# Hybrid decoder block on eight cores: norms of q and k kept as per-token scalars, the delta rule's RMS moved off ScalarE, and a new order of the attention tiles

## The chip, the cores and the metric

The kernel runs on all 8 cores of one Trainium2 chip. Each core takes two of the 16 sequences and runs the same program on them, one sequence after the other; the cores exchange nothing. The metric is the device time in microseconds of the slowest core. A core has TensorE (PE), VectorE (DVE), ScalarE (ACT), GpSimd (POOL) and SyncE (SP), each with its own queue of instructions, worked off in order; a wait holds up everything behind it in the same queue.

## The reference, cut to what matters

One decoder layer. After an RMSNorm, one projection feeds two mixers side by side: a native sparse attention (compressed, selected and windowed branch, 8 heads) and a gated delta rule (4 heads of 128, chunks of 64 tokens). Their outputs are normed, projected and added to x; a SwiGLU follows.

```python
def l2norm(x):
    return x * lax.rsqrt(jnp.sum(x * x, axis=-1, keepdims=True) + RMS_EPS)

def gated_delta_rule(q, k, v, g, beta):
    ...
    q = chunks(q) * (Dk ** -0.5)
    ...
    kb = k * beta[..., None]
    a = jnp.where(strict, jnp.einsum('nbhcd,nbhed->nbhce', kb, k) * decay, 0.0)
    tmat = lax.linalg.triangular_solve(a + eye, jnp.broadcast_to(eye, a.shape), left_side=True,
                                       lower=True, unit_diagonal=True)
    u = tmat @ (v * beta[..., None])
    w = tmat @ (kb * jnp.exp(gc)[..., None])
    qk = jnp.where(incl, jnp.einsum('nbhcd,nbhed->nbhce', q, k) * decay, 0.0)
    def step(S, xs):
        ...
        v_new = u_i - w_i @ S
        o = (q_i * jnp.exp(gc_i)[..., None]) @ S + qk_i @ v_new
        S = S * jnp.exp(g_last)[..., None] + jnp.einsum('bhck,bhcv->bhkv', k_i * jnp.exp(g_last - gc_i)[..., None], v_new)
        return S, o

def gdn_mixer(qkv, z, b, a, conv_w, a_log, dt_bias, norm_g):
    ...
    qkv = jax.nn.silu(causal_depthwise_conv(qkv, conv_w)).astype(jnp.float32)
    ...
    q = l2norm(q.reshape(B, T, GDN_HEADS, GDN_HEAD_DIM))
    k = l2norm(k.reshape(B, T, GDN_HEADS, GDN_HEAD_DIM))
    ...
    o = gated_delta_rule(q, k, v, g, beta)
    o = rmsnorm(o, norm_g) * jax.nn.silu(z.reshape(B, T, GDN_HEADS, GDN_HEAD_DIM).astype(jnp.float32))
    return o.reshape(B, T, GDN_WIDTH).astype(z.dtype)
```

The norm of q is a factor per token and head of the output o, and an RMSNorm over the same 128 columns follows. The norm of k is a factor per token that can be moved into beta and into the rows of the triangular matrix.

## The kernel before, in words

For each of its two sequences a core runs six stages, with a barrier of all engines between them: `norm`, `proj` (the attention's projections), `gproj` (projections of the delta rule, with convolution, silu and the norms of q and k), the mixers (attention and delta rule together), `out`, `ffn`.

**gproj.** 64 tiles of 128 features by 512 tokens: 32 of q and k, 16 of v, 16 of z. For a tile PE does 8 matmuls into one of 6 banks of PSUM (`pe_gproj`); ACT copies it to `xbuf` and, scaled, to `acc` (`copy_x`); DVE adds three taps of the convolution into `acc` (three instructions, each waiting for the one before); ACT takes the silu into `gq`. On ACT the two copies of tile n+1 come before the silu of tile n. `xbuf` and `acc` have two buffers. After the 64 tiles stands a tail of 32 steps over the tiles of q and k: POOL squares (`sqb`), PE sums over the partitions with a matrix of ones, ACT takes Ln and Exp (`lnb`), and DVE multiplies the tile of `gq` by the result.

**Mixers.** The attention works on score tiles of 128 keys by up to 512 queries, 576 in a sequence: PE makes the scores in a bank of `STB`, ACT takes Exp into a buffer of `PT`, PE multiplies by V into a bank of `OUTB`; at the end of each head and branch DVE reads that bank out. A list of steps (`nsa_schedule`) sets the order, the same for every engine: two lanes of heads and branches taken in turn, three output banks, and values two tiles behind the scores. The four tiles of the compressed branch (one for each head, for the group that comes next) stand together at the start of each of the eight parts. The delta rule works on 16 tiles of 128 tokens, in 17 periods of 11 slots: in a period PE, ACT, DVE and POOL prepare tile i (`pre`) and scan tile i-1 (`scan`), a step a slot, through three rotating banks (`RECB`). `mixers` puts the attention's tiles between these steps in every queue. Late in a period the output tile `ofin` is normed: ACT squares it head by head with a sum, then Ln and Exp into `gs`; POOL multiplies (`onb`); PE transposes it (step `OT`, slot 10); DVE multiplies into `zT` (`mix`). At four places ACT likewise takes the squares of 512 columns of attention output (`onsa`) for the attention's RMS, all four at once.

## Time and profile before

| | |
|---|---|
| time, median of 3 runs | 3060.32 us (3045.93 to 3255.68) |
| the profiled execution | 3043.03 us; span of its slowest core 3041.5 us |
| busy share: PE, DVE, ACT, POOL | 80%, 49%, 48%, 21% |
| chain that ended last | PE 57%, DVE 18%, issue 10%, ACT 9%, DMA 4% |
| granted clock of TensorE, cores | 0.889 to 0.894 |
| gproj with its tail, first sequence | 182.3 to 386.5 us of the span |
| mixers, first sequence | 386.5 to 982 us |
| mixers, second sequence | 1895 to 2491 us |

The page was taken on the slowest of the eight cores. Its busy share is an average over stages with different limits: in `ffn` PE is busy nearly without a gap, in the tail of gproj it does almost nothing, and in the mixers no engine is full. The stages are therefore read one by one. The second sequence repeats the first with the same lengths within 1 us a stage.

### The profile page before, as it was taken

How to read it: one execution, taken by the hardware profiler on the slowest of the kernel's cores; microseconds unless marked ns; L12 is line 12 of the kernel's file. 1: busy time of each engine (PE TensorE's matmuls, PEld its weight loads, DVE VectorE, ACT ScalarE, POOL GpSimd, SP SyncE). 2: the span in 40 equal slices, each digit the busy share in tenths (PEclk: the TensorE clock that was granted, in tenths of full speed). 3: DMA queues.
4: the chain of work that ended last, by engine and by line, in shares of the span. 5: the costliest groups of instructions: out<-in, count | busy, mean ns of one | idle time of the engine just before them, and what ended most of it. 6: DMA issues, size and time to landing. Idle time of an engine off the chain costs nothing.

```text
span 3041.5 us, 53568 instructions; the slowest of 8 cores (3025.9 to 3041.5 us)
## 1 busy us (share of the span) xinstructions
...
## 2 busy tenths in 40 slices
...
GB/s 202 1 15 25 4 5 2 6 8 5 5 5 19 242 115 111 100 87 60 90 185 1 18 25 1 5 5 5 5 5 5 5 54 220 122 95 117 77 51 95
DMA packets 65693, 167.55 MB, mean 55 GB/s; under 512 B 8976, under 2 KB 9104, under 8 KB 64656
## 3 DMA queue, kind: packets, MB, share of 16 engines
...
q14 instruction: 120, 0.98, 0.1%
...
## 4 chain that ended last, share of the span: by engine, by line
PE 57%; DVE 18%; issue 10%; ACT 9%; DMA 4%; DVEq 1%; POOL 1%; ACTq 0%; SPq 0%; POOLq 0%
PE ps L385 55%; DVE s_gacc L399 5%; ACT s_PT L388 3%; DMA s_xt<-x 2%; ACT s_junk L388 2%; ACT s_glnb L388 1%; DMA s_oxt<-x 1%; DVE s_gq L391 1%; DVE s_sm L391 1%; DVE s_gM L391 1%; DVE s_Sst L391 1%; DVEq L58 1%; DVE s_gSbf L391 1%; DVE s_gY L1198 1%; DVE s_impsum L391 1%
## 5 line engine op out<-in xcount | busy, mean ns | idle before, releaser
L388 ACT ACTIVATE s_PT<-ps 128x512 bf16<-128x512 f32 (+3 forms) x1152 | 541.2, 498 | 242.3 <-PE ps L385 230.2
L385 PE MATMUL ps<-s_hT,s_fwgu 128*128 128x512 bf16 x2816 | 612.1, 381 | 4.0 <-DVE s_hT L391 4.0
L385 PE MATMUL ps<-s_QK 96*128 96x512 bf16 (+3 forms) x1088 | 396.0, 369 | 138.0 <-ACT s_PT L388 130.6
L385 PEld LDWEIGHTS ps<-s_hT,s_fwgu 128*128 128x128 bf16 x2816 | 276.3, 98 | 339.1 <-issue 9.4
L391 DVE TENSOR_TENSOR s_factT<-ps,s_fsgt 128x512 bf16<-128x512 f32 x176 | 121.7, 691 | 486.5 <-PE ps L385 472.7
L388 ACT ACTIVATE s_fsgt<-ps 128x512 bf16<-128x512 f32 x176 | 105.1, 597 | 484.7 <-PE ps L385 484.7
L385 PE MATMUL ps<-s_Vtok,s_PT 128*128 128x65 bf16 x3296 | 302.1, 205 | 31.3 <-DVE s_onsa L391 24.2
L385 PE MATMUL ps<-s_fwd,s_factT 128*128 128x512 bf16 x1408 | 304.5, 379 | 0.0
L385 PEld LDWEIGHTS ps<-s_Vtok,s_PT 128*128 128x128 bf16 x3296 | 237.2, 107 | 140.8 <-issue 80.5
L385 PE MATMUL ps<-s_hT,s_gwb 128*128 128x512 bf16 x1024 | 240.3, 388 | 24.4 <-ACT s_gacc L388 18.5
L399 DVE SCALAR_TENSOR_TENSOR s_gacc<-s_gxbuf,s_convw,s_gacc 128x512 f32<-128x512 f32 x288 | 214.8, 765 | 35.4 <-ACT s_gacc L388 13.8
L385 PEld LDWEIGHTS ps<-s_fwd,s_factT 128*128 128x128 bf16 x1408 | 137.8, 98 | 166.1
L1362 POOL DMA_DIRECT2D s_fwgu<-wg x88 | 46.9, 533 | 762.5 <-PE ps L385 758.2
L385 PEld LDWEIGHTS ps<-s_QK 96*128 96x128 bf16 x1088 | 113.8, 105 | 187.6 <-issue 174.6
L385 PE MATMUL ps<-s_cbf 128*128 128x128 bf16 (+1 forms) x768 | 197.2, 257 | 0.0
L391 POOL TENSOR_TENSOR s_onsa<-s_onsa,s_tmpo 128x256 f32<-128x256 f32 x128 | 92.5, 723 | 490.0 <-DVE s_tmpo L391 489.7
L385 PEld LDWEIGHTS ps<-s_hT,s_gwb 128*128 128x128 bf16 x1024 | 98.1, 100 | 151.8 <-issue 52.0
L388 ACT ACTIVATE s_fjunk<-s_fx3t 128x1024 bf16<-128x1024 f32 x32 | 33.8, 1057 | 255.2 <-DVE s_fx3t L391 255.2
L391 DVE TENSOR_TENSOR s_gM<-ps,s_gM 128x512 bf16<-128x512 f32 x160 | 109.8, 687 | 40.4 <-PE ps L385 37.4
L511 PE MATMUL ps<-s_cbf,s_hn 128*128 128x128 bf16 x256 | 32.4, 306 | 114.7 <-DVE s_hn L395 114.7
L385 PE MATMUL ps<-s_wqk,s_hT 128*128 128x512 bf16 x512 | 119.1, 387 | 3.8 <-DVE s_hT L391 2.0
L391 DVE TENSOR_TENSOR s_fx3t<-ps,s_fx2t 128x512 f32<-128x512 f32 x64 | 44.2, 691 | 158.4 <-PE ps L385 158.4
...
## 6 DMA issues: line engine op xcount, KB each, us to landing
...
```

Source lines behind the costliest of these rows:

```text
L58: e.wait_ge(self.sem, v)
L385: return e.matmul(out, lhsT, rhs, start=start, stop=stop, skip_group_check=skip)
L388: return e.activation(out=out, in_=in_, func=func, **kw)
L391: return e.tensor_tensor(out=out, in0=in0, in1=in1, op=op)
L399: return e.scalar_tensor_tensor(out=out, in0=in0, scalar=scalar, in1=in1, op0=op0, op1=op1)
L511: t = e.transpose(psb[6 + i % 2][:, k * 128:(k + 1) * 128], n_hn[i % 2][:, k * 128:(k + 1) * 128], ident)
L1198: e.tensor_copy(out=Y[1 - l % 2][:], in_=v4(rec_bank(f"Y{l}", i))).then_inc(*r_dve.up((f"Y{l}", s, i)))
L1362: e.dma_start(out=wgu[rg][:], in_=wg_d[u % NFC]).then_inc(*wgu_in[rg].up((s, u), 16))
```

## The change

1. **Norms.** `gq` keeps q and k as they come from the silu. ACT squares each of the 32 tiles right behind its silu; PE sums with the squares as weights and a single column of ones as moving operand, four matmuls of one column a tile, all into columns of bank 5 (so five banks are left for the projection). The tail of 32 steps is gone. In its place stand two instructions of ACT (Ln, Exp) and six of DVE over 64 values a partition, which give `rk`, `rk2` and `epsq` and scale `beta_all`, `nbeta` and `bg_all`. The factor of q goes into the epsilon of the output's RMS.
2. **RMS off ScalarE.** The squares of `ofin` are taken by POOL (`osq`), summed by DVE (`tensor_reduce`), and POOL adds the epsilon and raises to the power of -0.5. For the attention's RMS the four squares stay on ACT but stand two tiles apart, and POOL does the power.
3. **The delta rule's last step later.** The transposition `OT` of tile i-1 and its `mix` move from slot 10 of its own period to slot 3 of the next.
4. **Attention tiles.** One lane in place of two; three score banks and two output banks in place of two and three; values three tiles behind the scores (`LAG`), five buffers of `PT`; the compressed branch's four tiles stand four positions apart.

```diff
-    for items in ([(0, 1), (1, 2), (2, 1), (3, 2)], [(0, 2), (1, 1), (2, 2), (3, 1)]):
+    for items in ([(h, br) for h in range(4) for br in (1, 2)],):
-NOB = 3
+NOB = 2
+LAG = 3
+NPT = LAG + 2
+        if plan:
+            for h, tile in enumerate(tiles):
+                plan.insert(4 * h, tile)
-            if len(late) > 2:
+            if len(late) > LAG:
-            if k > 0 and k % 2 == 0 and m == 8:
+            if k > 0 and k % 2 == 0 and m in (6, 8, 10, 12):
+                steps.append(("sq", k // 2 - 1, m // 2 - 3))
+            if k > 0 and k % 2 == 0 and m == 14:
                 steps.append(("rms", k // 2 - 1))
...
-        for it in range(32):
-            src = gq[:, it // 4, (it % 4) * 512:(it % 4 + 1) * 512]
-            g_act.wait_ge(e, ("silu", s, it))
-            if it >= 2:
-                g_pe.wait_ge(e, ("sumsq", s, it - 2))
-            tt(e, sqb[it % 2][:], src, src, ALU.mult).then_inc(*g_pool.up(("sq", s, it)))
...
+        def sums(n):
+            g_act.wait_ge(e, ("sq", s, n))
+            for i4 in range(4):
+                col = ((n % 4) * 4 + i4) * 8 + n // 4
+                m_ = mm(e, ps[5][:, col:col + 1], sqb[n % 2][:, i4 * 128:(i4 + 1) * 128], ones_bf[:, 0:1], True, True)
+            m_.then_inc(*g_pe.up(("sumsq", s, n)))
-                if n >= 6:
-                    g_act.wait_ge(e, ("x", s, n - 6))
+                if n >= 5:
+                    g_act.wait_ge(e, ("x", s, n - 5))
+                if 3 <= n < 35:
+                    sums(n - 3)
...
                 act(e, gq[:, cg, tb * 512:(tb + 1) * 512], acc[b][:], AF.Silu).then_inc(*g_act.up(("silu", s, n)))
+                if n >= 2:
+                    g_pe.wait_ge(e, ("sumsq", s, n - 2))
+                g_act.wait_ge(e)
+                act(e, sqb[b][:], gq[:, cg, tb * 512:(tb + 1) * 512], AF.Square).then_inc(*g_act.up(("sq", s, n)))
-        for it in range(32):
...
-            act(e, lnb[b][:], ps[it % 6][:], AF.Ln, bias=eps_ap).then_inc(*g_act.up(("ln", s, it)))
-            g_act.wait_ge(e)
-            act(e, lnb[b][:], lnb[b][:], AF.Exp, scale=-0.5).then_inc(*g_act.up(("rs", s, it)))
+        g_dve.wait_ge(e, ("kss", s))
+        act(e, rk[:], rk2[:], AF.Ln).then_inc(*g_act.up("ln"))
+        g_act.wait_ge(e)
+        act(e, rk[:], rk[:], AF.Exp, scale=-0.5).then_inc(*g_act.up(("rk", s)))
...
-            tt(e, src, src, lnb[it % 2][:], ALU.mult).then_inc(*g_dve.up(("l2", s, it)))
...
+        ts(e, rk2[:], ss[:, :, 4:8], EPS, None, ALU.add).then_inc(*g_dve.up(("kss", s)))
+        ts(e, epsq[:], ss[:, :, 0:4], EPS, EPS * 128 * 128, ALU.add, ALU.mult).then_inc(*g_dve.up("epsq"))
+        g_act.wait_ge(e, ("rk", s))
+        e.reciprocal(out=rk2[:], in_=rk2[:]).then_inc(*g_dve.up("rk2"))
+        tt(e, beta_all[:], beta_all[:], rk[:], ALU.mult).then_inc(*g_dve.up("betak"))
+        for per_token in (nbeta, bg_all):
+            tt(e, per_token[:], per_token[:], rk2[:].rearrange("p a b -> p (a b)"), ALU.mult).then_inc(*g_dve.up(("folded", s)))
...
-    STB = [0, 1]
-    OUTB = [2, 3, 4]
+    STB = [0, 1, 2]
+    OUTB = [3, 4]
-    SCAN_STEPS = [["V0"], ["O0"], ["D0"], [], ["V1"], ["O1"], ["D1"], ["OQ"], [], [], ["OT"]]
+    SCAN_STEPS = [["V0"], ["O0"], ["D0"], [], ["V1"], ["O1"], ["D1"], ["OQ"], [], [], []]
+            if slot == 3 and period >= 2:
+                REC_ORDER.append(("OT", period - 2))
...
-        for h in range(4):
-            r_act.wait_ge(e)
-            act(e, junk3[:], ofin[:, h, :], AF.Square, accum_out=gs[k][:, h:h + 1]).then_inc(*r_act.up("sq"))
-        r_act.wait_ge(e)
-        act(e, gs[k][:, 4:8], gs[k][:, 0:4], AF.Ln, bias=eps128_ap, scale=1.0 / 128).then_inc(*r_act.up("ln"))
-        r_act.wait_ge(e)
-        act(e, gs[k][:, 4:8], gs[k][:, 4:8], AF.Exp, scale=-0.5).then_inc(*r_act.up(("rstd", s, i)))
...
+        r_pool.wait_ge(e, ("osq", s, i))
+        e.tensor_reduce(out=st_[:, 0:4], in_=osq[:], axis=AX.X, op=ALU.add).then_inc(*r_dve.up(("ssq", s, i)))
...
+        r_dve.wait_ge(e, ("ofin", s, i))
+        tt(e, osq[:], ofin[:], ofin[:], ALU.mult).then_inc(*r_pool.up(("osq", s, i)))
+        yield
+        yield
+        r_dve.wait_ge(e, ("ssq", s, i))
+        r_pool.wait_ge(e)
+        tt(e, gs[k][:, 4:8], gs[k][:, 0:4], epsq[:, i, :], ALU.add).then_inc(*r_pool.up("ms"))
+        r_pool.wait_ge(e)
+        tt(e, gs[k][:, 4:8], gs[k][:, 4:8], cst[:, 5:6].to_broadcast([128, 4]), ALU.pow).then_inc(*r_pool.up(("rstd", s, i)))
```

**The order on ACT in gproj.** The queue of ACT, tiles of q and k, before (`gxbuf` and `gacc` are the two copies, `gq` the silu):

```order
L388 ACTIVATE s_gq<-s_gacc_117 128x512
L388 ACTIVATE s_gxbuf_115<-ps 128x512
L388 ACTIVATE s_gacc_117<-ps,s_convw 128x512
L388 ACTIVATE s_gq<-s_gacc_118 128x512
L388 ACTIVATE s_gxbuf_116<-ps 128x512
L388 ACTIVATE s_gacc_118<-ps,s_convw 128x512
```

and of the change:

```order
L398 ACTIVATE s_gq<-s_gacc_120 128x512
L398 ACTIVATE s_gsqb_124<-s_gq 128x512
L398 ACTIVATE s_gxbuf_118<-ps 128x512
L398 ACTIVATE s_gacc_120<-ps,s_convw 128x512
L398 ACTIVATE s_gq<-s_gacc_121 128x512
L398 ACTIVATE s_gsqb_125<-s_gq 128x512
L398 ACTIVATE s_gxbuf_119<-ps 128x512
L398 ACTIVATE s_gacc_121<-ps,s_convw 128x512
```

A fourth instruction of 512 columns stands in each tile's round, between the silu and the copies of a later tile.

**The order on ACT at the delta rule's RMS.** The queue of ACT in the sixth period of the mixers, before, from the last copy of the inversion (`gX`) to the copy `gwTn` (`s_PT` are the attention's Exp):

```order
L388 ACTIVATE s_gX_153<-ps 128x512
L388 ACTIVATE s_PT_127<-ps 128x512
L388 ACTIVATE s_junk_141,s_gs_144<-s_gofin 128x128 x4
L388 ACTIVATE s_gs_144<-s_gs_144,s_cst 128x4
L388 ACTIVATE s_gs_144<-s_gs_144 128x4
L388 ACTIVATE s_PT_128<-ps 128x512
L388 ACTIVATE s_PT_125<-ps 128x512
L388 ACTIVATE s_PT_126<-ps 128x128
L388 ACTIVATE s_PT_127<-ps 128x512
L388 ACTIVATE s_PT_128<-ps 128x256
L388 ACTIVATE s_gwTn_167<-ps 128x512
```

and the same stretch of the change:

```order
L398 ACTIVATE s_gX_155<-ps 128x512
L398 ACTIVATE s_PT_130<-ps 128x512
L398 ACTIVATE s_PT_126<-ps 128x512
L398 ACTIVATE s_PT_127<-ps 128x512
L398 ACTIVATE s_PT_128<-ps 128x512
L398 ACTIVATE s_PT_129<-ps 128x512
L398 ACTIVATE s_junk_142,s_fst<-s_onsa_132 128x512
L398 ACTIVATE s_gwTn_169<-ps 128x512
```

The six instructions on `gofin` and `gs` are gone; between two tiles of Exp stands one square of the attention's RMS.

**The order on PE at the compressed branch.** The queue of PE in the second period of scan, before (`s_kcT` are scores of the compressed branch, `s_vca` its values, `s_Vtok` values of the others; `s_g...` belongs to the delta rule):

```order
L385 MATMUL ps<-s_QK,s_kcT_72 128x512
L385 MATMUL ps<-s_cbf 128x512
L385 MATMUL ps<-s_vca_74,s_PT_126 128x97 x4
L385 MATMUL ps<-s_QK 128x512
L385 MATMUL ps<-s_cbf 128x128
L385 MATMUL ps<-s_vca_74,s_PT_127 128x97 x4
L385 MATMUL ps<-s_gvnew,s_gkdd_162 128x128 x4
L385 MATMUL ps<-s_QK 128x512
L385 MATMUL ps<-s_cbf 128x128
L385 MATMUL ps<-s_vca_74,s_PT_128 128x97 x4
```

and of the change:

```order
L395 MATMUL ps<-s_vca_77,s_PT_126 128x97 x4
L395 MATMUL ps<-s_gq 128x128 x4
L1136 MATMUL ps<-s_cbf,s_gq 128x128 x4
L395 MATMUL ps<-s_QK,s_kcT_75 128x512
L395 MATMUL ps<-s_cbf 128x512
L395 MATMUL ps<-s_Vtok,s_PT_127 128x65 x4
L395 MATMUL ps<-s_QK 128x128
L395 MATMUL ps<-s_cbf 128x128
L395 MATMUL ps<-s_Vtok,s_PT_128 128x65 x3
```

Where three products with `s_vca` followed each other within a few rows, each with its own output bank to be read out by DVE, tiles of the other branches now stand between them.

## Rows read from the trace of the kernel before

**Rows 1.** Windows, two stages: us, then busy (instructions) per engine, clock, DMA

```profile
337.00:387.00 50.00, 17.91 (x34) 3.47 (x35) 36.78 (x32) 43.21 (x66) 42.07 (x32) 0.55 0.00 1
387.00:982.00 595.00, 429.08 (x4928) 312.33 (x4926) 363.43 (x820) 400.65 (x952) 170.61 (x186) 0.84 0.03 5
```

**Rows 2.** Timeline of gproj: start, us, engine, line, operation, count [idle before <-releaser]

```profile
219.28 15.84 DVE L399 SCALAR_TENSOR_TENSOR s_gacc<-s_gxbuf,s_convw,s_gacc 128x512 f32<-128x512 f32 x20
...
221.82 0.63 ACT L388 ACTIVATE s_gq<-s_gacc 128x512 bf16<-128x512 f32 x1 [0.67 <-DVE s_gacc L399]
...
222.36 0.58 ACT L388 ACTIVATE s_gxbuf<-ps 128x512 f32<-128x512 f32 x1
...
222.84 0.68 ACT L388 ACTIVATE s_gacc<-ps,s_convw 128x512 f32<-128x512 f32 x1
```

**Rows 3.** Timeline, gproj of the first sequence, where POOL's first squares run

```profile
303.56 4.68 DVE L399 SCALAR_TENSOR_TENSOR s_gacc<-s_gxbuf,s_convw,s_gacc 128x512 f32<-128x512 f32 x3
...
304.78 2.04 POOL L391 TENSOR_TENSOR s_gsqb<-s_gq 128x512 bf16<-128x512 bf16 x2
```

**Rows 4.** Timeline, the tail's start on ACT and the mixers' first matmul

```profile
338.21 1.28 ACT L388 ACT_TABLE_LOAD   x1 [0.99 <-PE ps L385]
...
339.51 0.69 ACT L388 ACTIVATE s_glnb<-ps,s_cst 128x512 f32<-128x512 f32 x1
...
340.29 0.63 ACT L388 ACTIVATE s_glnb<-s_glnb 128x512 f32<-128x512 f32 x1
...
386.56 1.44 PE L385 MATMUL ps<-s_gsp,s_cbf 128*128 128x512 bf16 x3 [6.12 <-DVE s_gq L391]
```

**Rows 5.** Timeline of ACT in ffn: a square behind a silu

```profile
1223.16 1.06 ACT L388 ACTIVATE s_fjunk<-s_fx3t 128x1024 bf16<-128x1024 f32 x1 [11.42 <-DVE s_fx3t L391]
...
1224.38 1.28 ACT L388 ACT_TABLE_LOAD   x1
```

**Rows 6.** Timeline of the mixers, all engines, at one RMS of the delta rule

```profile
615.24 0.17 DVE L391 TENSOR_TENSOR s_sm<-s_sm,s_gat 128x4 f32<-128x4 f32 x1
615.35 0.32 ACT L388 ACTIVATE s_junk<-s_gofin 128x128 bf16<-128x128 f32 x1
...
617.84 1.37 ACT L388 ACTIVATE s_PT<-ps 128x512 bf16<-128x512 f32 x3
...
618.13 1.04 POOL L391 TENSOR_TENSOR s_gonb<-s_gofin,s_gs 128x512 bf16<-128x512 f32 x1 [0.97 <-ACT s_gs L388]
...
618.56 0.22 PE L385 MATMUL ps<-s_QK 96*128 96x128 bf16 x1 [1.50 <-ACT s_PT L388]
618.57 0.62 DVE L391 TENSOR_TENSOR s_sm<-s_sm,s_gat 128x4 f32<-128x4 f32 x1
```

**Rows 7.** Waits, mixers of the first sequence: who <- whom: us, times, longest

```profile
ACT s_PT L388 <- PE ps L385: 114.9, 195, 11.8
...
PE ps L385 <- ACT s_PT L388: 69.1, 110, 2.3
...
DVE s_zT L399 <- PE ps L1274: 47.1, 12, 5.6
...
DVE s_gX L391 <- POOL s_gEA L391: 40.5, 9, 5.8
...
PE ps L385 <- DVE s_onsa L391: 16.7, 14, 2.6
PE ps L385 <- DVE s_Sst L391: 15.6, 18, 2.5
...
PE ps L1274 <- POOL s_gonb L391: 9.4, 4, 5.6
```

**Rows 8.** Windows, the 35 us of the mixers in which PE issued most

```profile
632.00:667.00 35.00, 27.64 (x365) 20.71 (x365) 22.73 (x41) 26.44 (x63) 13.01 (x15) 0.95 0.01 2
```

**Rows 9.** Groups by line, mixers of the first sequence: busy, mean ns | idle before

```profile
L391 DVE TENSOR_TENSOR s_sm<-s_sm,s_gat 128x4 f32<-128x4 f32 x96 | 25.5, 266 | 10.0
...
L388 ACT ACTIVATE s_junk<-s_onsa 128x512 bf16<-128x512 f32 x16 | 10.1, 629 | 4.9 <-POOL s_onsa L391 3.5
```

More of the change, by code:

```diff
@@ L1 @@
 import contextlib
+import math
 import numpy as np
@@ L118, in nsa_schedule @@
         half = len(tiles) + len(plan) // 2
-        for m, (k_, item) in enumerate(tiles + plan):
+        if plan:
+            for h, tile in enumerate(tiles):
+                plan.insert(4 * h, tile)
+        else:
+            plan = tiles
+        for m, (k_, item) in enumerate(plan):
             steps.append(("st", n, k_ // 2, k_ % 2, item))
@@ L139, in nsa_schedule @@
         values(*late.pop(0))
-    steps.append(("rms", 3))
+    steps += [("sq", 3, tq) for tq in range(4)] + [("rms", 3)]
     passing("tp", 3, 0)
@@ L225, in build_program @@
     decS = sb("decS", [128, 128], F32)
+    rk, rk2, epsq = (sb(n_, [128, NT, 4], F32) for n_ in ("rk", "rk2", "epsq"))
     eps_ap, one_ap, eps128_ap = cst[:, 0:1], cst[:, 1:2], cst[:, 4:5]
@@ L288, in build_program @@
     sqb = [al(f"sqb{i}", [128, 512], BF16) for i in range(2)]
-    lnb = [al(f"lnb{i}", [128, 512], F32) for i in range(2)]
     al = Arena(B0)
-    PT = [al(f"PT{i}", [128, 512], BF16) for i in range(4)]
+    PT = [al(f"PT{i}", [128, 512], BF16) for i in range(NPT)]
     onsa = [al(f"onsa{i}", [128, 4, 512], F32) for i in range(2)]
@@ L972, in act_attn @@
                 a_pe.wait_ge(e, ("st", s, n))
-                if n >= 4:
-                    a_pe.wait_ge(e, ("pv", s, n - 4))
-                act(e, PT[n % 4][:, c0:c1], ps[STB[n % NST]][:, c0:c1], AF.Exp, scale=0.125).then_inc(*a_act.up(("exp", s, n)))
-            elif step[0] == "rms":
-                c = step[1]
+                if n >= NPT:
+                    a_pe.wait_ge(e, ("pv", s, n - NPT))
+                act(e, PT[n % NPT][:, c0:c1], ps[STB[n % NST]][:, c0:c1], AF.Exp, scale=0.125).then_inc(*a_act.up(("exp", s, n)))
+            elif step[0] == "sq":
+                _, c, tq = step
                 a_pool.wait_ge(e, ("sum", s, c))
@@ L981, in act_attn @@
                     a_dve.wait_ge(e, ("onbf", s, c - 1))
-                for tq in range(4):
-                    a_act.wait_ge(e)
-                    act(e, junk2[:], onsa[c % 2][:, tq, :], AF.Square, accum_out=fst[:, tq:tq + 1]).then_inc(*a_act.up("sq"))
                 a_act.wait_ge(e)
-                act(e, fst[:, 4:8], fst[:, 0:4], AF.Ln, bias=eps_ap, scale=1.0 / 512).then_inc(*a_act.up("ln"))
-                a_act.wait_ge(e)
-                act(e, fst[:, 4:8], fst[:, 4:8], AF.Exp, scale=-0.5).then_inc(*a_act.up(("rstd", s, c)))
+                act(e, junk2[:], onsa[c % 2][:, tq, :], AF.Square, accum_out=fst[:, tq:tq + 1]).then_inc(*a_act.up(("sq", s, c)))
         yield
@@ L1075, in pool_attn @@
                 a_pool.at["sum", s, c] = a_pool.n
+            elif step[0] == "rms":
+                c = step[1]
+                a_act.wait_ge(e, ("sq", s, c))
+                if c:
+                    a_dve.wait_ge(e, ("onbf", s, c - 1))
+                a_pool.wait_ge(e)
+                ts(e, fst[:, 4:8], fst[:, 0:4], 1.0 / 512, EPS, ALU.mult, ALU.add).then_inc(*a_pool.up("ms"))
+                a_pool.wait_ge(e)
+                tt(e, fst[:, 4:8], fst[:, 4:8], cst[:, 5:6].to_broadcast([128, 4]), ALU.pow).then_inc(*a_pool.up(("rstd", s, c)))
         yield
@@ L1231, in pe_scan, with output_transposed @@
     def pe_scan(e, s, i):
+        def output_transposed(i):
+            b = rec_take(e, s, "OT", i)
+            r_pool.wait_ge(e, ("onb", s, i))
+            for h in range(4):
+                t = e.transpose(psb[b][:, h4(h)], onb[:, h, :], ident)
+            t.then_inc(*r_pe.up(("OT", s, i)))
         k = i % NSET
```

69 lines of the change are left out of this document (32 added, 37 removed).

## The prediction

> **What bounds the kernel now.** I read the page first, then windows cut at the stages, then the timeline inside each stage that the change touches, then the waits of the mixers. The change touches two stages of each sequence. The projection's tail (337 to 387) lasts 50 us in which PE does 34 matmuls at a clock of 0.55, nearly all of it at the lower level, 1.2 GHz, while POOL, ACT and DVE pass 32 tiles along [rows 1]. The mixers last 595 us, with PE busy 429, ACT 401, DVE 363: no engine is full, so time goes with waits of in-order queues on each other [rows 1]. ACT waits 115 us for scores and PE 69 us for Exp [rows 7]: each holds the other up. The mixers' clock is 0.84 [rows 1], a mix of both levels. All the other stages have no changed instruction; I cost them at nothing.
>
> **1. The tail goes.** ACT finishes the last tile of z at 338.21 - 0.99 = 337.22, and the mixers' first matmul starts at 386.56, released by DVE's last multiplication [rows 4]: 49.3 us a sequence. What stands there instead, in a chain: the table load, 1.28 us [rows 4], which stays because Ln comes behind a silu, then Ln, Exp and four small instructions of DVE on 64 columns. No row has these shapes here; their floor is nothing, their ceiling the 512-column rows, 0.69 + 0.63 [rows 4] and four times 15.84 / 20 = 0.79 [rows 2], 4.5 us. I take 2, below the middle, as 64 columns are an eighth. So 49.3 - 3.3 = 46.0 saved, 92.0 for two sequences. The two additions of DVE for `rk2` and `epsq` run while PE works through z and cost nothing.
>
> **2. POOL's squares go.** Where its first two ran, three taps took 4.68 us, not 3 x 0.79 = 2.4 [rows 2, 3]: 2.3 saved, 4.6 in all.
>
> **3. A square joins each of 32 rounds of ACT.** DVE sets the pace now: three taps, 2.38 us a tile. ACT's round is silu 0.54 and copy 0.48 from start to start, copy 0.68, in all 1.70, and it idles 0.67 [rows 2]. The square waits for the whole silu: 0.63 + 0.09 (the gap between Ln and Exp, 340.29 - 340.20 [rows 4]) + 0.54 in place of 0.54, so the round is 2.42. The buffers close a loop over two tiles: tile n's taps end, silu 0.16 later (221.82 against 219.28 + 2.38), round 2.42, handoff 0.09, taps of n+2 2.38: 5.05 for two, 2.53 a tile, 0.15 more than now. Times 32 and two sequences: +9.6. Bounds: 0 if the slack hides it, 0.72 x 64 = 46 if it adds in full; I take the loop. PE's four one-column matmuls a tile wait for the square of three tiles ago, queued ahead of the next projection tile. ACT needs that tile two rounds (5 us) later, and PE needs 8 matmuls, 1.7 us; even with a lead of five banks for six, nothing. Halo copies and weight loads on POOL's queue are not moved.
>
> **4. Mixers, ACT.** At one RMS ACT holds the Exp queue from 615.35 to 617.84, 2.49 us, and PE then sits 1.50 us for it [rows 6]. 16 a sequence: 24 us of PE's waits (nothing to 40, the whole block). Four blocks of the attention's RMS, 16 squares of 0.63 [rows 9], become singles; I count nothing for them.
>
> **5. Mixers, the last step.** DVE stands 47.1 us in front of `zT`, up to 5.6 at a time, and PE 9.4 for `onb` [rows 7]. Seven slots later both are done: 9.4 goes whole. Behind DVE's wait are queued the reads that free the banks and feed PE; PE's rows that name DVE are 15.6 (`Sst`) and smaller ones. Of 47.1 I take 20; bounds 0 (idle that costs nothing) and 47. What is late next: the chain abs, exp, `EA`, `X`, where DVE waits 40.5 [rows 7]; it is untouched and stays.
>
> **6. Mixers, tile order.** Compressed tiles apart: PE's 16.7 on `s_onsa` [rows 7] halves, 8 (0 to 16.7). Third score bank and lag 3: of PE's 69.1 on Exp, 45 is left after step 4; with two banks, scores n wait for Exp n-2 and ACT has one tile of 0.6 us to live on. A bank more covers a wait of about that much. I take half, 22 (0 to 45).
>
> **7. What the mixers get more of.** POOL 16 squares of `ofin` like the 1.04 of `gonb` [rows 6] and 36 tiny ones, in the slots where it waited for ACT; DVE 16 reductions, about 0.7 each, 11 us; I charge 8. Here a port matters: a DVE instruction of 0.17 took 0.62 beside POOL's 1.04 [rows 6]; over 96 of them the mean is 0.266 [rows 9], 9 us in a stage where POOL is busy 171 [rows 1]. 17 us more of POOL stretch them by 1. The Trainium skill ("SBUF — State Buffer", Who interferes with whom) states that a DVE instruction with two SBUF inputs and a GpSimd instruction that reads SBUF lock each other out for their whole length; if every new square met one, it would be 17 us a sequence, and the time 33 us above mine. The rows carry the lock but put few DVE instructions in its way: most read PSUM.
>
> Steps 4 to 7: 24 + 29 + 30 - 8 = 75 a sequence, 595 to 520, 150 in all. A cross-check from above: at the pace of the best 35 us (365 matmuls, clock 0.95 [rows 8]) the 4928 would take 473, 122 less.
>
> **Sum.** 3043 (profiled execution; span 3041.5) - 92.0 - 4.6 + 9.6 - 150 = 2806. The runs' median, 3060, is 17 above that execution and their lowest 3 above; I add 9: **2815**. Steps 1 to 3 alone are worth 87.
>
> **Rivals.** *Waits move instead of going.* Queues stay coupled, PE stops at the next neighbour, DVE (which gains work) keeps PE waiting at X, Y and M; the mixers gain 0 to 60. For it: four engines in order, and DVE already waits 40.5 for `EA`. Against: ACT's block and the two-bank loop are real stretches of one engine. At 20 a sequence: 3043 - 87 - 40 + 9 = 2925.
>
> *The best pace everywhere.* With PE rarely idle the clock is granted at 2.4 GHz nearly throughout, as in that window at 0.95, and all stretches run like it: 3043 - 87 - 244 + 9 = 2721. Against: that window has few compressed tiles and long groups.
>
> *Bank turns, on the slower side.* With two output banks in place of three, each new group (64), compressed tile (32), `sel` and `tp` (8 each), 112 a sequence, may find its bank not yet read, as DVE is held up elsewhere (5.8 us for `EA`). PE stops, the scores behind it stop, ACT starves. Its price is per turn: 0.39 us a turn (43.5 / 112) eats steps 1 to 3; from 0.6 a turn, with no other gain, the kernel is over 2% slower than 3060; at 0.9, 3043 - 87 + 202 + 9 = 3167. Against: turns are now evenly spaced, and one bank is always spare, as with two lanes on three.
>
> *It does not do what it says.* If Square needed another table than silu, each of 64 rounds would load twice, 64 x 2 x 1.28 = 164: 2979. The trace all but excludes it: in ffn a square ran behind silus without a load, which came only before Ln [rows 5].
>
> **Chances.** Forecast, mixers 60 to 100 shorter: 0.52. Waits move: 0.27. Best pace: 0.16. Bank turns: 0.04. Table loads: 0.01. The range 2725 to 2925 takes all of the first, two thirds of the second and most of the third, 0.82; it spans the mixers' 20 to 120 and steps 1 to 3 within their bounds. A measurement here tells about 2% from no change. Every case but bank turns lies under 0.98 x 3060 = 2999: faster 0.94; within 2% 0.03, slower 0.03, both from that case.
>
> **What would show it.** Step 1: a first matmul of the mixers about 3 us behind ACT's last silu of z. Step 3: a pace of 2.5 us a tile in q and k, 2.4 in v. Step 4: no Exp gap over 1 us at the RMS. Step 5: DVE's wait for PE before `zT` near nothing. Step 6: PE's waits on `s_onsa` and Exp halved. Bank turns would show as PE waiting for `s_tmpo` or `s_onsa` ahead of a group's first product. I am wrong if the mixers' length stays near 595 though these waits are gone: then the order of the delta rule's own steps sets it.

## The result, and the profile after

The changed kernel took 2840.77 us (median of 4 runs, 2834.88 to 2948.2), the kernel before 3054.04 (4 runs) beside it: ratio 0.9304, 95% interval 0.9271 to 0.9337, or 7.0% faster. The forecast was 2815, range 2725 to 2925. In some runs one group of four cores ran at a lower granted clock than the other; ratios here and below leave such runs out, while a median in us is of all runs.

The profiled execution took 2834.88 us against 3043.03, 208 less. By stage: gproj with its tail 204.2 to 161.6 us in the first sequence and 203.1 to 161.9 in the second, 84 for both; the mixers 596.3 to 532.4 and 596.7 to 532.9, 127.6 for both. (gproj is counted from its first matmul to the first of the mixers, the mixers from there to the first matmul of `out`.) The first gproj starts 4 us later, at 186.4 (182.4 before); the kernels of the experiments, unchanged up to there as well, start it between 182.8 and 186.1, so most of this is scatter of executions. The other stages kept their length.

From the page of the kernel after: span, busy time of each engine, and the chain that ended last.

```profile
span 2833.4 us, 53104 instructions; the slowest of 8 cores (2818.8 to 2833.4 us)
PE 2314.1 (82%) x17716; PEld 1308.7 (46%) x17716; DVE 1438.0 (51%) x2825; ACT 1325.6 (47%) x2751; POOL 627.4 (22%) x879
PE 61%; DVE 15%; issue 9%; ACT 6%; DMA 5%; POOL 3%; DVEq 1%; ACTq 0%; SPq 0%; POOLq 0%
```

The chain's share of ACT fell from 9 to 6%, DVE's from 18 to 15%.

**The tail's place.** Timeline of the kernel after, ACT, DVE and PE, from the last silu of z to the first matmul of the mixers (start, length, engine, line, operation; in brackets the idle time before it and who ended it):

```profile
344.11 0.60 ACT L398 ACTIVATE s_zT<-ps 128x512 bf16<-128x512 f32 x1 [1.13 <-PE ps L395]
344.73 1.28 ACT L398 ACT_TABLE_LOAD   x1
346.02 0.60 ACT L398 ACTIVATE s_rk<-s_rk 128x64 f32<-128x64 f32 x2
346.73 0.55 DVE L846 RECIPROCAL s_rk<-s_rk 128x64 f32<-128x64 f32 x1 [26.09 <-ACT s_rk L398]
...
348.07 0.81 PE L395 MATMUL ps<-s_gsp,s_cbf 128*128 128x512 bf16 x3 [4.06 <-DVE s_bg_all L401]
```

These answer to [rows 4]. From ACT's last silu (344.71) to the first matmul are 3.4 us; before they were 49.3. One table load of 1.28 us is left, and Ln with Exp on 64 columns takes 0.60 in all.

**The conv loop.** Timeline of the kernel after, gproj, two tiles on DVE and the round of ACT between them:

```profile
224.28 4.83 DVE L409 SCALAR_TENSOR_TENSOR s_gacc<-s_gxbuf,s_convw,s_gacc 128x512 f32<-128x512 f32 x6 [0.31 <-ACT s_gacc L398]
...
226.83 0.63 ACT L398 ACTIVATE s_gq<-s_gacc 128x512 bf16<-128x512 f32 x1 [0.35 <-DVE s_gacc L409]
...
227.55 0.63 ACT L398 ACTIVATE s_gsqb<-s_gq 128x512 bf16<-128x512 bf16 x1
228.09 0.58 ACT L398 ACTIVATE s_gxbuf<-ps 128x512 f32<-128x512 f32 x1
...
228.57 0.68 ACT L398 ACTIVATE s_gacc<-ps,s_convw 128x512 f32<-128x512 f32 x1
...
229.42 4.84 DVE L409 SCALAR_TENSOR_TENSOR s_gacc<-s_gxbuf,s_convw,s_gacc 128x512 f32<-128x512 f32 x6 [0.30 <-ACT s_gacc L398]
```

DVE, which ran without a gap in [rows 2], now stops 0.30 us once in two tiles, and two tiles take 229.42 - 224.28 = 5.14 us, 2.57 a tile. The square starts 0.72 behind its silu (227.55 - 226.83), as it reads what the silu wrote, and everything behind it on ACT is pushed back.

**The mixers.** Windows of the kernel after (us; busy time and count for PE, weight loads, DVE, ACT, POOL; granted clock; DMA share; GB/s): the piece with the short tail, and the mixers of the first sequence.

```profile
344.00:347.00 3.00, 0.01 (x1) 0.00 (x0) 0.27 (x1) 2.39 (x4) 0.00 (x0) 1.00 0.00 0
347.00:879.00 532.00, 391.29 (x4928) 292.28 (x4928) 372.31 (x839) 354.81 (x784) 213.04 (x242) 0.88 0.04 6
```

Against [rows 1]: the same 4928 matmuls, PE busy 391 instead of 429 at a granted clock of 0.88 instead of 0.84, and idle 141 us instead of 166. So 38 of the 63 us of this window show up as shorter busy time and only 25 as shorter waits. ACT lost 46 us of work, POOL gained 42, DVE 9.

Waits of the kernel after in the mixers, first sequence (who waited <- for whom: us in all, times, longest):

```profile
ACT s_PT L398 <- PE ps L395: 106.0, 131, 11.6
DVE s_gX L401 <- POOL s_gEA L401: 38.7, 11, 6.6
PE ps L395 <- ACT s_PT L398: 14.4, 34, 1.3
PE ps L395 <- DVE s_Sst L401: 14.1, 20, 2.2
PE ps L395 <- DVE s_gM L401: 14.1, 19, 3.5
PE ps L395 <- DVE s_gY L1221: 12.1, 4, 7.5
PE ps L395 <- DVE s_onsa L401: 10.0, 9, 2.7
PE ps L395 <- DVE s_gosb L401: 9.6, 9, 4.8
PE ps L1259 <- POOL s_gonb L401: 6.4, 1, 6.4
PE ps L395 <- DVE s_tmpo L401: 5.5, 7, 2.4
PE ps L970 <- DVE s_tmpo L401: 4.6, 1, 4.6
DVE s_zT L409 <- PE ps L1259: 3.6, 1, 3.6
```

Against [rows 7]: PE's wait for Exp went from 69.1 to 14.4 and DVE's in front of `zT` from 47.1 to 3.6. But PE waits more for the delta rule's steps on DVE: `gM` 14.1 (6.3 before), `gY` 12.1 (5.7), `gosb` 9.6 (4.9); and the output banks (`onsa`, `tmpo`) cost 20.1 where they cost 17.2. PE waited 55 us less for Exp, yet its idle time fell by only 25: about 30 were taken up by other waits, 22 of them by those just named.

### The profile page after: what moved, and what is told of

Read it like the earlier page. It is cut to its first block, busy times and chain, and to the rows that moved or that the text cites. A ratio compares the mean times of both kernels' runs of the same rounds, so it can differ in the third digit from the quotient of the medians.

```text
span 2833.4 us, 53104 instructions; the slowest of 8 cores (2818.8 to 2833.4 us)
## 1 busy us (share of the span) xinstructions
PE 2314.1 (82%) x17716; PEld 1308.7 (46%) x17716; DVE 1438.0 (51%) x2825; ACT 1325.6 (47%) x2751; POOL 627.4 (22%) x879
## 4 chain that ended last, share of the span: by engine, by line
PE 61%; DVE 15%; issue 9%; ACT 6%; DMA 5%; POOL 3%; DVEq 1%; ACTq 0%; SPq 0%; POOLq 0%
PE ps L395 59%; DMA s_xt<-x 3%; DVE s_gacc L409 2%; DMA s_oxt<-x 2%; DVE s_gM L401 1%; DVE s_sm L401 1%; ACT s_PT L398 1%; DVE s_gSbf L401 1%; DVE s_Sst L401 1%; DVEq L59 1%; ACT s_gq L398 1%; ACT s_gxbuf L398 1%; ACT s_gacc L398 1%; ACT s_junk L398 1%; DVE s_impsum L401 1%
## 5 line engine op out<-in xcount | busy, mean ns | idle before, releaser
L398 ACT ACTIVATE s_PT<-ps 128x512 bf16<-128x512 f32 (+3 forms) x1152 | 519.3, 503 | 217.8 <-PE ps L395 211.3
L395 PE MATMUL ps<-s_QK 96*128 96x512 bf16 (+3 forms) x1088 | 365.9, 348 | 27.4 <-ACT s_PT L398 25.6
L395 PE MATMUL ps<-s_Vtok,s_PT 128*128 128x65 bf16 x3296 | 285.3, 198 | 22.1 <-DVE s_onsa L401 14.0
L395 PEld LDWEIGHTS ps<-s_Vtok,s_PT 128*128 128x128 bf16 x3296 | 220.0, 101 | 125.0 <-issue 52.8
L395 PE MATMUL ps<-s_cbf 128*128 128x128 bf16 (+1 forms) x768 | 188.3, 247 | 0.0
L395 PEld LDWEIGHTS ps<-s_hT,s_gwb 128*128 128x128 bf16 x1024 | 95.3, 99 | 109.2 <-issue 14.1
```

The source lines that it names most:

```text
L395: return e.matmul(out, lhsT, rhs, start=start, stop=stop, skip_group_check=skip)
L398: return e.activation(out=out, in_=in_, func=func, **kw)
```

## The experiments

Two theories of the mixers were weighed. By the prediction's, each part takes away a wait of its own, and their worths add up. By the rival, the waits are a chain through in-order queues: what one part frees is stopped at the next neighbour, and a part counts only where the others have cleared the way.

All are written as edits of the changed kernel (`+` is the experiment's line) unless said otherwise. The diffs are shortened; `...` marks lines left out, among them waits. Lengths of stages are of the profiled execution, slowest core.

### The norms alone

The kernel before with the three functions of gproj from the change, nothing else. Shortened diff against the kernel before:

```diff
-            mm(e, ps[it % 6][:], ones_bf, sqb[it % 2][:], True, True).then_inc(*g_pe.up(("sumsq", s, it)))
...
-            tt(e, src, src, lnb[it % 2][:], ALU.mult).then_inc(*g_dve.up(("l2", s, it)))
+                act(e, sqb[b][:], gq[:, cg, tb * 512:(tb + 1) * 512], AF.Square).then_inc(*g_act.up(("sq", s, n)))
...
+        act(e, rk[:], rk2[:], AF.Ln).then_inc(*g_act.up("ln"))
```

In this kernel q's factor stays out of the output's RMS: its epsilon is a constant.

> The kernel before with part 1 alone: squares on ACT behind the silus, sums by one-column matmuls, factors folded into beta, nbeta and bg; the mixers are those of before (their epsilon is left a constant). The traces of before and after gave 43.3 us less a sequence for gproj with its tail (204.2 to 160.9) and 62 for the mixers. If the two parts are separate, this run gives 3054 - 87 = 2967, mixers 595 as before. Rival: the mixers also gained from part 1 (no cold clock at their start, unnormed q and k): then 2955 or less, with mixers under 590.

Measured: 2962.96 us, ratio 0.9749 (0.9727 to 0.9772). gproj 162.5 and 161.2 us (161.6 and 161.9 in the change), mixers 600.6 and 597.0 (596.3 and 596.7 before). The norms give 84 us in their own stage; the profiled execution is 80 us shorter. So 2.5 points of the 7.0% are the norms, and the other 4.5 come with the three parts in the mixers. The rival expectation, that the mixers too gain from the norms (under 590 us), is excluded.

### Each of the three parts undone

Three kernels, each the change with one part put back. Tile order, banks and lag as before:

```diff
-    for items in ([(h, br) for h in range(4) for br in (1, 2)],):
+    for items in ([(0, 1), (1, 2), (2, 1), (3, 2)], [(0, 2), (1, 1), (2, 2), (3, 1)]):
...
-NOB = 2
-LAG = 3
+NOB = 3
+LAG = 2
...
+        plan = tiles + plan
...
-            if k >= 0 and m == 12 + LAG and k < 7:
+            if k >= 0 and m == 7 and k < 7:
                 steps.append(("top", k + 1))
...
-    STB = [0, 1, 2]
-    OUTB = [3, 4]
+    STB = [0, 1]
+    OUTB = [2, 3, 4]
```

The change had also moved the step `top` (it picks the blocks of the selected branch for the group that comes next) from the tile numbered 7 of each part to 15; this run puts it back too.

> The changed kernel with part 4 undone: two lanes, two score banks, three output banks, lag 2, compressed tiles together. Theory A (the Exp queue: most of the mixers' 62 came from the third score bank and the lag): 40 or more a sequence come back, 2841 + 80 = 2920 or above, with PE's wait for Exp back over 40 us. Theory B (my sum: a third each from ACT's block, the last step and the order): + 50, 2890. Theory C (the last step's wait for zT was the cause): under + 20, 2860.

The delta rule's last step back in slot 10 of its own period:

```diff
-    SCAN_STEPS = [["V0"], ["O0"], ["D0"], [], ["V1"], ["O1"], ["D1"], ["OQ"], [], [], []]
+    SCAN_STEPS = [["V0"], ["O0"], ["D0"], [], ["V1"], ["O1"], ["D1"], ["OQ"], [], [], ["OT"]]
...
-                if i:
-                    output_transposed(i - 1)
...
+        output_transposed(i)
```

> The changed kernel with part 3 undone: OT and mix back in slot 10 of the same period; the RMS stays on POOL and DVE. The chain ofin, square, reduction, power, onb (1.04 + 0.68 + 1.03 + 1.04 and handoffs, over 4 us) then has three slots, 9 us. Theory A: + 10 or less, 2850. Theory B: 29 a sequence, + 58, 2900, with DVE again over 40 us in front of zT. Theory C: + 80 or more.

The RMS of the delta rule's output back on ACT (epsilon a constant; the attention's four squares stay spread out):

```diff
+        for h in range(4):
...
+            act(e, junk3[:], ofin[:, h, :], AF.Square, accum_out=gs[k][:, h:h + 1]).then_inc(*r_act.up("sq"))
...
+        act(e, gs[k][:, 4:8], gs[k][:, 0:4], AF.Ln, bias=eps128_ap, scale=1.0 / 128).then_inc(*r_act.up("ln"))
...
+        act(e, gs[k][:, 4:8], gs[k][:, 4:8], AF.Exp, scale=-0.5).then_inc(*r_act.up(("rstd", s, i)))
...
-        tt(e, osq[:], ofin[:], ofin[:], ALU.mult).then_inc(*r_pool.up(("osq", s, i)))
```

> The changed kernel with the delta rule's RMS back on ACT: four squares with sums, Ln and Exp, 2.49 us a period (the epsilon left a constant); POOL and DVE lose the square, the reduction and the power. Theory A: with three score banks and lag 3 the block hurts less, and DVE is relieved of 11 us: between - 10 and + 20, 2831 to 2861. Theory B: the block costs 24 a sequence and DVE's relief gives 8 back: + 32, 2873. If DVE is now what PE waits for (66 us of PE's waits name DVE): faster than the changed kernel.

Measured: 0.9546 (0.9529 to 0.9563) without the tile order, 0.9509 (0.9492 to 0.9526) without the late last step, 0.9517 (0.9496 to 0.9537) without the RMS. Each undone part takes away 2.1 to 2.4 points. Together that would be 6.6 points, while the mixers gave 4.5: the parts are not additive, and a part alone had to be tried. Against the theories stated beforehand, in us a sequence of the mixers: the order's 36 lies between A (40 or more) and B (25), the late step's 30 is B's 29, and the RMS's 33 is above all of them (B: 16).

### Each part alone

The norms with one part each; the edits are the ones above, two of them put back at once. The attention's spread squares stay in all three.

> Of parts 2 to 4 the order of the attention tiles alone: the delta rule's RMS is back on ACT and OT in slot 10 (part 1 and the attention's spread squares stay). Each of the three single undos gave back 30 to 36 us a sequence, 100 together, where all three are worth 66. Theory D (chained waits: a slot is as long as its slowest queue, and each part removes one of several waits that stand one behind the other, so a part is worth little while another is left): 5 to 15 a sequence over part 1 alone, ratio to before 0.965 to 0.972. Theory E (the parts are substitutes in pairs, each single one already worth 30): 0.955.

> Of parts 2 to 4 the later last step alone, order and the delta rule's RMS as before. It removes DVE's wait for zT (47 us) and PE's for onb (9) and nothing else. Theory D: 5 to 15 a sequence, 0.965 to 0.972. My sum had 29 a sequence for it: 0.956.

> Of parts 2 to 4 the delta rule's RMS on POOL and DVE alone, OT in slot 10 and the old order. The chain from ofin to onb is now 4 us or more on POOL and DVE, against 2.5 + 1.04 before, so DVE waits longer for zT: this can be worth nothing or cost. Theory D: 0 to 10 a sequence, 0.968 to 0.975. My sum had 24 - 8 = 16: 0.964.

Measured, in the order of the three texts above: 0.9548 (0.9479 to 0.9616), 0.9765 (0.972 to 0.9809), 0.9634 (0.9606 to 0.9661). Theory D, a little for each part, missed for the order, which alone gave 33 us a sequence where D had 5 to 15, and for the last step, which gave none. All eight combinations, with the mean length of the two mixers and, in the first, three waits (us):

| parts in | ratio | mixers, mean | PE on Exp | PE on `onb` | DVE before `zT` |
|---|---|---|---|---|---|
| none | 0.9749 | 598.8 | 68.5 | 7.7 | 47.3 |
| RMS | 0.9634 | 582.7 | 40.8 | 24.5 | 34.9 |
| last step | 0.9765 | 603.0 | 63.4 | 5.6 | 5.2 |
| order | 0.9548 | 565.3 | 44.6 | 6.6 | 27.4 |
| RMS, last step | 0.9546 | 568.7 | 42.0 | 6.4 | 4.1 |
| RMS, order | 0.9509 | 562.4 | 12.9 | 30.6 | 30.6 |
| last step, order | 0.9517 | 565.7 | 43.2 | 5.6 | 4.8 |
| all | 0.9304 | 532.7 | 14.4 | 6.4 | 3.6 |

(The row "none" also lacks the spread squares.) How much such a length scatters shows in two kernels further down that alter only gproj and leave the mixers as in the change: theirs lasted 535.9 and 535.4, and 532.9 and 536.0. Differences under some 4 us therefore say nothing. Three things are read from the table.

*The order* is worth 20 to 37 us whatever stands beside it. *The last step alone* is worth nothing: 603.0 against 598.8, though 42 of the 47 us that DVE waited before `zT` are gone. With the order and without the RMS it is worth nothing either (565.7 against 565.3). The waits of that kernel, mixers of the first sequence, show where it went:

```profile
DVE s_sm L1015 <- PE ps L391: 66.4, 21, 10.2
...
DVE s_gX L397 <- POOL s_gEA L397: 52.6, 10, 8.2
...
PE ps L1254 <- POOL s_gonb L397: 5.6, 1, 5.6
DVE s_zT L405 <- PE ps L1254: 5.2, 2, 4.8
```

`sm` is the first read of a finished output bank of the attention. DVE now reaches it early and stands there, 66.4 us for PE instead of 36.8, and 52.6 us for `EA` at `X` instead of 39.8: 30 and 13, together the 42 that left `zT`. DVE was waiting for work that PE had not finished, and moving the place of the wait freed nobody. With the RMS on POOL, however, the same move gives 14 us without the order and 30 with it. *The RMS* is likewise worth 16 us (3 with the order) without the late last step and 33 to 34 with it. These two need each other, and the column on `onb` says why: moving the RMS to POOL raises PE's wait for `onb` from 7.7 to 24.5 (6.6 to 30.6 with the order), and the later step takes it back to 6.4. So the longer chain to `onb` is what the late step hides: it takes 18 us off PE's wait where the stage gains 14, and 24 where it gains 30. Timeline of the kernel with RMS and order but the last step early, POOL, DVE and PE, one tile of the delta rule:

```profile
635.73 1.04 POOL L401 TENSOR_TENSOR s_osq<-s_gofin 128x512 f32<-128x512 f32 x1 [3.67 <-DVE s_gofin L401]
636.87 0.69 DVE L1341 TENSOR_REDUCE s_gs<-s_osq 128x4 f32<-128x512 f32 x1
638.11 1.03 POOL L401 TENSOR_TENSOR s_gs<-s_gs,s_cst 128x4 f32<-128x4 f32 x1
639.34 1.04 POOL L401 TENSOR_TENSOR s_gonb<-s_gofin,s_gs 128x512 bf16<-128x512 f32 x1 [0.20 <-PE ps L395]
640.53 0.38 PE L1256 MATMUL ps<-s_cbf,s_gonb 128*128 128x128 bf16 x4 [1.05 <-POOL s_gonb L401]
```

From the first square to the end of `onb` are 640.38 - 635.73 = 4.65 us (5.65 at the tile before, where the reduction stood in DVE's queue); on ACT it was 615.35 to 619.17, 3.8 [rows 6]. The RMS left ACT free but became longer itself, and PE waited for it.

### Banks and lag alone undone

Three output banks, two score banks and values two tiles behind, with one lane and the spread compressed tiles kept:

```diff
-NOB = 2
-LAG = 3
+NOB = 3
+LAG = 2
...
-    STB = [0, 1, 2]
-    OUTB = [3, 4]
+    STB = [0, 1]
+    OUTB = [2, 3, 4]
```

> The changed kernel with two score banks, three output banks, lag 2 and four buffers of PT; the single lane and the spread compressed tiles stay. If the third score bank is what part 4 is worth (undone whole it gave back 36 a sequence): ratio 0.950 to 0.955, PE's wait for Exp at about 42 us. If the lane and the spreading are: 0.933 to 0.938, and waits for output banks under 15.

Measured: a ratio can't be given. In the profiled execution the cores 0 to 5 took 2848 to 2871 us at a granted clock of 0.93, against 2819 to 2833 for the change, and the cores 6 and 7 took 2910 at 0.91. On core 0 the mixers last 551.0 us against 532.9: +18 a sequence. Windows of that core, this kernel and then the kernel after:

```profile
348.40:899.40 551.00, 402.84 (x4928) 297.12 (x4926) 372.95 (x836) 366.35 (x784) 211.56 (x241) 0.90 0.03 6
```

```profile
346.90:879.80 532.90, 389.88 (x4912) 292.42 (x4930) 372.35 (x836) 354.69 (x784) 213.17 (x243) 0.88 0.04 6
```

PE's wait for Exp is 45.8 us here against 14.4, its waits for `onsa` 3.6 against 10.0. So this trade, a third score bank and the lag for the third output bank, is half of the 36 us that part 4 gives back when undone. Expected was the whole of part 4 or nothing of it; the run lies between. The granted clock is higher in the mixers that take longer (0.90 and 0.88).

### Compressed tiles together

```diff
-            for h, tile in enumerate(tiles):
-                plan.insert(4 * h, tile)
...
+        plan = tiles + plan
...
-            if k >= 0 and m == 12 + LAG and k < 7:
+            if k >= 0 and m == 8 and k < 7:
                 steps.append(("top", k + 1))
```

> The changed kernel with the compressed branch's four tiles together at the start of each part, as before. With two output banks four such tiles in a row turn them every tile. My step gave the spreading 8 us a sequence: ratio 0.936. If two banks make it worse than with three: 0.945 or more, with PE's waits for s_onsa over 30 us. If it is worth nothing: 0.930.

Measured: ratio 0.9313 (0.9293 to 0.9333) against 0.9304, mixers 534.6 and 534.3. Waits, mixers of the first sequence:

```profile
PE ps L391 <- DVE s_onsa L397: 28.2, 21, 2.5
...
PE ps L391 <- ACT s_PT L394: 12.6, 29, 1.3
```

The wait for `onsa` rises from 10.0 to 28.2 and the stage by 2, which is within its scatter. The spreading of these tiles moves waits about and is worth nothing that can be measured.

### The square behind the next two copies

ACT takes the square of tile n-1 after the copies of tile n+1, so that it doesn't stand behind its own silu:

```diff
+            if 1 <= n <= 32:
+                j = n - 1
+                if j >= 2:
+                    g_pe.wait_ge(e, ("sumsq", s, j - 2))
+                g_act.wait_ge(e, ("silu", s, j))
+                act(e, sqb[j % 2][:], gq[:, j // 4, (j % 4) * 512:(j % 4 + 1) * 512], AF.Square).then_inc(*g_act.up(("sq", s, j)))
...
-                if n >= 2:
-                    g_pe.wait_ge(e, ("sumsq", s, n - 2))
-                g_act.wait_ge(e)
-                act(e, sqb[b][:], gq[:, cg, tb * 512:(tb + 1) * 512], AF.Square).then_inc(*g_act.up(("sq", s, n)))
```

> The changed kernel, with the square of tile n behind the copies of tile n+2 on ACT in place of before them. The two-buffer loop is then 0.16 + 0.54 + 0.48 + 0.68 + 0.09 + 2.38 = 4.33 for two tiles, under DVE's 4.76, so the pace of 32 tiles goes back from 2.57 to 2.38: 0.19 x 64 = 12 us, ratio 0.9304 - 0.004 = 0.926. If the rest of gproj hangs on something else, no difference.

Measured: 2821.12 us, ratio 0.9258 (0.9234 to 0.9281), the lowest of all kernels here; gproj 154.1 and 153.6, mixers 535.9 and 535.4. Timeline, gproj:

```profile
223.88 8.72 DVE L409 SCALAR_TENSOR_TENSOR s_gacc<-s_gxbuf,s_convw,s_gacc 128x512 f32<-128x512 f32 x11
...
225.58 0.63 ACT L398 ACTIVATE s_gq<-s_gacc 128x512 bf16<-128x512 f32 x1 [0.16 <-DVE s_gacc L409]
...
227.95 0.63 ACT L398 ACTIVATE s_gq<-s_gacc 128x512 bf16<-128x512 f32 x1 [0.16 <-DVE s_gacc L409]
```

DVE runs again without a gap, 2.37 us a tile (227.95 - 225.58), as in [rows 2]; ACT takes the same instructions. So what the square costs the change, 7.5 us in the first sequence and 8.2 in the second, comes from its place in the queue and not from its work.

### Early decays

The edit stands on top of the kernel with the square behind the copies. The decays of tile i+1 (`D` on PE, abs and exp on ACT, `EA` on POOL) are made in slot 10 of period i, which takes away what DVE waits for at `X`:

```diff
-    PRE_STEPS = [["D"], ["K"], ["KQ", "T"], ["XT"], ...
+    PRE_STEPS = [[], ["K"], ["KQ", "T"], ["XT"], ...
...
+            if slot == NSLOT - 1 and period < NT - 1:
+                REC_ORDER.append(("D", period + 1))
...
```

> The kernel with the late squares (ratio 0.9258), and the decay step D, its abs and Exp on ACT and MB, EA, EQ on POOL moved for tile i+1 from slot 0 to the end of slot 10 of period i. DVE waits 38.7 us a sequence for EA ahead of X, once in most periods. Theory G (what is left is the chain D, abs, Exp, EA, X at a period's start): the wait goes to under 15 us and the mixers lose 10 to 20 a sequence, ratio 0.912 to 0.920. Theory H (DVE's waits ahead of X are idle that costs nothing, as those for zT were when the last step alone was moved): ratio 0.924 to 0.928 although the wait is gone.

Measured: 2827.58 us, ratio 0.9296 (0.9281 to 0.9311); mixers 537.2 and 535.9, no gain (theory G had 10 to 20 us a sequence). Waits, mixers of the first sequence:

```profile
DVE s_gX L401 <- PE ps L395: 17.8, 6, 5.9
...
DVE s_gX L401 <- POOL s_gEA L401: 12.1, 2, 6.2
```

Against the kernel it stands on, DVE's wait for `EA` fell from 40.9 to 12.1, and 17.8 came back at once as a wait for PE's product. PE's busy time fell too, 393.6 to 385.3, and the stage did not: PE waited more for Exp (14.0 to 20.4) and for `onsa` (10.1 to 15.6). So removing this wait of DVE gave nothing; the run does not separate whether it was slack or whether the decays cost as much at their new place.

### The square on POOL

In the changed kernel, POOL takes the square of tile n-2 behind the halo copy of tile n:

```diff
+                j = n - 2
...
+                    tt(e, sqb[j % 2][:], src, src, ALU.mult).then_inc(*g_pool.up(("sq", s, j)))
...
-                g_act.wait_ge(e)
-                act(e, sqb[b][:], gq[:, cg, tb * 512:(tb + 1) * 512], AF.Square).then_inc(*g_act.up(("sq", s, n)))
```

> The changed kernel with the 32 squares of gproj on POOL inside the loop, behind the halo copy, in place of ACT: the same sums on PE. Before, POOL's first two squares (2.04 us) stretched three taps of DVE from 2.4 to 4.68. If a square and a tap shut each other out for their whole length, each tile takes about 1.0 us more on DVE: 3.4 a tile in place of 2.57, + 27 a sequence, ratio 0.948. If they merely share, ACT's relief shows: 2.4 a tile, ratio 0.927.

Measured: 2857.25 us, ratio 0.9382 (0.9365 to 0.9399), between the two cases expected (0.948 and 0.927); gproj 172.7 and 172.2 us. Timeline, gproj:

```profile
223.28 7.93 DVE L409 SCALAR_TENSOR_TENSOR s_gacc<-s_gxbuf,s_convw,s_gacc 128x512 f32<-128x512 f32 x8
224.72 0.63 ACT L398 ACTIVATE s_gq<-s_gacc 128x512 bf16<-128x512 f32 x1 [1.27 <-DVE s_gacc L409]
...
225.56 1.49 POOL L401 TENSOR_TENSOR s_gsqb<-s_gq 128x512 bf16<-128x512 bf16 x1 [0.22 <-ACT s_gq L398]
...
227.68 0.63 ACT L398 ACTIVATE s_gq<-s_gacc 128x512 bf16<-128x512 f32 x1 [1.27 <-DVE s_gacc L409]
```

The pace is 2.96 us a tile against 2.38 without squares on POOL: each square stretches DVE's taps by 0.58 us, and takes 1.49 itself where it can take 1.04. DVE alone, narrower windows, shows which tap it is:

```profile
225.39 0.75 DVE L409 SCALAR_TENSOR_TENSOR s_gacc<-s_gxbuf,s_convw,s_gacc 128x512 f32<-128x512 f32 x1
...
226.25 1.34 DVE L409 SCALAR_TENSOR_TENSOR s_gacc<-s_gxbuf,s_convw,s_gacc 128x512 f32<-128x512 f32 x1
```

The square is issued at 225.56, in the middle of one tap, and is 0.45 us longer; the tap after it takes 1.34 in place of 0.75. The Trainium skill ("SBUF — State Buffer", Who interferes with whom) says that a DVE instruction with two inputs in SBUF and a GpSimd instruction that reads SBUF share a port pair under an exclusive lock. The trace agrees: each waits for what is left of the other, 0.45 and 0.59, in sum one square of 1.04. The expected 3.4 us a tile charged the whole square to the taps.

## Why the prediction was right or wrong, point by point

**Step 1, right.** 3.4 us stand where 3.3 were summed. Steps 1 to 3 together give 43.5 us a sequence, and gproj became 42.5 and 41.2 shorter. Step 3 cost about 3 more than charged, so about 2 us are gained at a place that no run shows.

**Step 2** has no run of its own. That a square of POOL beside the taps costs them something is what the kernel with the square on POOL shows, 0.58 us each; the prediction took 2.3 for two of them, 1.15 each, so its term may be too high by half.

**Step 3, mechanism right, size too low.** The loop over two buffers sets the pace: 2.57 us a tile where 2.53 was worked out, and putting the square elsewhere on the same queue brings back 7.5 and 8.2 us a sequence where 4.8 was charged.

**Step 4, right alone, wrong in what it leads to.** ACT's block was priced at 24 us of PE's wait on Exp; 27.7 went (68.5 to 40.8). Net 16 was forecast (24 less the 8 of step 7) and the RMS alone gave 16, but not for that reason: part of the 27.7 went into the new wait for `onb`, and with the late last step the same move gave 33 to 34. What the step lacked is the length of its own new chain: it counted POOL's additions as "tiny", and one of them is the power, 1.03 us, as long as a square of 512 columns. The chain to `onb` grew from 3.8 to 4.7 and more, and PE's wait for it by 17 us.

**Step 5, the failed step.** It took 9.4 us on `onb` and 20 of DVE's 47 before `zT`, 29 in all. Of the 20 nothing can be seen: without the RMS on POOL the move gained nothing (+4 us, and +0.4 with the order), though 42 us (23 with the order) of DVE's wait went, as DVE then waited for PE at the attention's output and for POOL at `X` instead. Of the 9.4 only 3 went: one wait of 6.4 is left, at the last tile, where PE has nothing else to do. Undoing the step in the full change costs 30, near the forecast, but for another reason: there PE's own wait for `onb` is 30.6 and falls to 6.4. The size came out by luck, from two errors: a wait of DVE that was slack, and a wait of PE that step 4 would create.

**Step 6, right for the banks, wrong for the tiles.** The third score bank and the lag were put at 22; undone they cost 18, and the wait on Exp is 31 us longer. Spread compressed tiles were put at 8 and gave 2, within the scatter. PE's wait for `onsa` was to halve and fell from 16.7 to 10.0, but its wait for the other output, `tmpo`, rose from 0.5 to 10.1. A term is missing: part 4 undone costs 36, banks and compressed tiles make 20, and some 16 are left for the one lane in place of two, with the later `top`. That is a subtraction, which parts that don't add up allow only roughly; neither was run alone.

**Step 7, right on the port, low on POOL's work.** The mean of `s_sm` went from 266 to 270 ns over 96, 0.4 us in all; 1 was allowed for, and 17 if every new square met a DVE instruction. But POOL was busy 42 us more, not 17 and 36 tiny ones: 16 of the tiny ones are the power, 16.4 us. The charge of 8 for DVE's reductions was not measured by itself. The groups of the kernel after, mixers of the first sequence (operation, count | busy, mean ns | idle before it):

```profile
L401 DVE TENSOR_TENSOR s_sm<-s_sm,s_gat 128x4 f32<-128x4 f32 x96 | 25.9, 270 | 10.0
...
L401 POOL TENSOR_TENSOR s_osq<-s_gofin 128x512 f32<-128x512 f32 x16 | 16.6, 1038 | 47.1 <-DVE s_gofin L401 47.1
L401 POOL TENSOR_TENSOR s_gs<-s_gs,s_cst 128x4 f32<-128x4 f32 x16 | 16.4, 1025 | 2.3
...
L1349 DVE TENSOR_REDUCE s_gs<-s_osq 128x4 f32<-128x512 f32 x16 | 10.9, 682 | 4.9 <-POOL s_osq L401 4.9
```

**The sum.** 2806 against 2834.9 for the profiled execution. Of the 29 us missing, 22 are the mixers (75 a sequence forecast, 64 measured), 3 are gproj, and 4 the later start of the first gproj, most of it scatter. The parts alone give 16, -4 and 33, together 45 of the 66 us that all three give; the rest needs the RMS and the last step together: as a pair they give 30 (33 beside the order) where the two alone make 12 (2 beside the order). Two slips in the prediction's text leave the sum alone: a bank turn must cost 0.7 us, not 0.6, before the kernel is 2% slower than 3060 (224 turns in 156 us), and the 0.03 for "within 2%" and 0.03 for "slower" can't both come out of a case given 0.04.

**The rivals.** "Waits move instead of going" is half true: 55 us of PE's wait for Exp went and PE's idle time fell by 25, with DVE's steps `gM`, `gY` and `gosb` next in line. The gain of 64 lies just above its bound of 60. "Best pace everywhere": the clock rose to 0.88, not 0.95. "Bank turns" exists, at `tmpo`, and is small: with two output banks and three for scores the mixers are 18 us shorter than with three and two. Table loads: one a sequence, as summed.

**What stays open.** How far the granted clock (0.84 to 0.88) is a cause. As an estimate, it would by itself turn 429 us of PE's busy time into 429 x 0.84 / 0.88 = 410; measured are 391, so half of the 38 us has no account here. Two runs speak against a simple link: the kernel with banks and lag undone has the higher clock and longer mixers, and the one with early decays has less PE busy time at an equal length. Why PE's waits for `gM`, `gY` and `gosb` grew, and what one lane is worth by itself, no run shows.
